# Sums of squares of queries and keys in two rounded products, three tiles later

## The edit

The squares are written by ScalarE as before, and a rounded copy of them as a second step (`square_high`). VectorE subtracts the copy from the squares and writes the rounded remainder (`square_low`). The product with the full-precision ones becomes two products with rounded ones, summed in the bank. The queries' sums move from inside the keys' second unit to behind it; the keys' sums move from behind the values' first unit to the last tile of the values' second, with `diff_out` now ahead of them.

```diff
+        square_high = sb("square_high", [2, TOK], F32R)
+        def square_low(n):
+            return sq_high[:, 2 * n:2 * n + 2, :]
...
             def diff_sums(n):
-                pe.wait_ge(*T.sq_ready.next())
+                pe.wait_ge(*T.squares_low.next())
                 sums_bank()
-                pe.matmul(sums[:, :], ones[:, :], flat(sq[n][:, :, :]), start=True, stop=True).then_inc(T.sums_ready.sem, 1)
+                pe.matmul(sums[:, :], ones_r[:, :], flat(square_high[:, :, :]), start=True, stop=False)
+                pe.matmul(sums[:, :], ones_r[:, :], flat(square_low(n)), start=False, stop=True).then_inc(T.sums_ready.sem, 1)
...
                     def in_k(n):
+                        if n == 1:
+                            diff_sums(0)
                         if live and n == 1:
                             turn_weights(wA)
...
                     def in_v(n):
-                        if n == 0:
-                            diff_sums(1)
-                            if live:
-                                diff_out()
+                        if live and n == 0:
+                            diff_out()
...
-                    pair(lambda k: xs[:, k, :], before=lambda k: diff_sums(0) if k == UK + 1 else None, after=in_k)
-                    pair(lambda k: xs[:, k, :], after=in_v, tokens_out=True)
+                    pair(lambda k: xs[:, k, :], after=in_k)
+                    pair(lambda k: xs[:, k, :], before=lambda k: diff_sums(1) if k == UK + 3 else None, after=in_v,
+                         tokens_out=True)
...
+            def head_squares(n):
+                f(sq[n][:, :, :], S[n][:, :, :], ACT.Square).then_inc(*T.act_step.one())
+                act.wait_ge(T.act_step.sem, T.act_step.now())
+                f(square_high[:, :, :], sq[n][:, :, :], ACT.Copy).then_inc(T.squares_high.sem, 1)
...
-                    squares_of(S[0], 0)
+                    head_squares(0)
...
-                    squares_of(S[1], 1)
+                    head_squares(1)
...
+            def squares_low(n):
+                dve.wait_ge(*T.squares_high.next())
+                tt(square_low(n), sq[n][:, :, :], square_high[:, :, :], ALU.subtract).then_inc(*T.squares_low.one())
...
                     if live:
                         diff_weights()
+                    squares_low(0)
                     split_units(1)
                     head_norm(qA, S[0], "a_q_norm_g_2")
...
                     evac(S[1][:, :, :], by="rows")
                     split_units(1)
+                    squares_low(1)
                     head_turn(qA, qturn)
                     head_norm(kA, S[1], "a_k_norm_g_2")
```

More of the change, by code:

```diff
@@ L201 @@
     "squares_summed", "turn_in", "out_squares", "gate_used", "gate_summed", "dve_step", "act_step", "store0", "store1",
-    "breaks_ready", "breaks_high", "stream_turned", "stream_rows", "rows_summed", "rows_out"]
+    "breaks_ready", "breaks_high", "stream_turned", "stream_rows", "rows_summed", "rows_out", "squares_high", "squares_low"]
 class Tallies:
@@ L218, in __init__ @@
          self.dve_step, self.act_step, self.store0, self.store1, self.breaks_ready, self.breaks_high,
-         self.stream_turned, self.stream_rows, self.rows_summed, self.rows_out, *slots) = [Tally(s) for s in sems]
+         self.stream_turned, self.stream_rows, self.rows_summed, self.rows_out, self.squares_high, self.squares_low, *slots) = [Tally(s) for s in sems]
         self.raw_in, self.unit_split = slots[:RING], slots[RING:]
@@ L230, in __init__ @@
                     self.gate_used, self.gate_summed, self.dve_step, self.act_step, self.store0, self.store1, self.breaks_ready, self.breaks_high,
-                    self.stream_turned, self.stream_rows, self.rows_summed, self.rows_out, *slots]
+                    self.stream_turned, self.stream_rows, self.rows_summed, self.rows_out, self.squares_high, self.squares_low, *slots]
     @contextmanager
@@ L1339, in _ @@
             residual_product(gates={0: 2, 10: 1, 14: 0}, order=OUT_ORDER)
-            T.sq_ready.n += KT // 2
             def diff_scores(c):
@@ L1366, in diff_out_sums @@
             def diff_out_sums():
-                T.sq_ready.n += 1
                 pe.wait_ge(*T.out_squares.next())
@@ L1396, in two_heads @@
                     pair(lambda k: xs[:, k, :], before=None if live else normed, after=in_q)
-                    pair(lambda k: xs[:, k, :], before=lambda k: diff_sums(0) if k == UK + 1 else None, after=in_k)
-                    pair(lambda k: xs[:, k, :], after=in_v, tokens_out=True)
+                    pair(lambda k: xs[:, k, :], after=in_k)
+                    pair(lambda k: xs[:, k, :], before=lambda k: diff_sums(1) if k == UK + 3 else None, after=in_v,
+                         tokens_out=True)
             two_heads(True)
-            with T.turns(pe, A_HEADS // 2 - 1, **splits(24), acc_read=6, heads_out=8, scores_read=4, sq_ready=6,
+            with T.turns(pe, A_HEADS // 2 - 1, **splits(24), acc_read=6, heads_out=8, scores_read=4, squares_low=4,
                          sums_read=6, mixed_read=2, weights_ready=2, turned_read=2, out_squares=2):
@@ L1936, in _ @@
             with T.turns(act, A_HEADS // 2 - 1, unit_used=24, acc_read=6, max_ready=4, scores_ready=4, scores_read=4,
-                         sums_ready=6, sums_read=6, turned_ready=2, turned_read=2, for_act=2, split_me=2, heads_out=8,
+                         sums_ready=6, sums_read=6, turned_ready=2, turned_read=2, for_act=2, split_me=2, heads_out=8, act_step=4,
                          raw_in0=6 * UNIT, raw_in1=6 * UNIT, raw_in2=6 * UNIT, raw_in3=6 * UNIT) as i:
@@ L2692, in diff_out @@
                     split_units(1)
-                dve.wait_ge(*T.sq_ready.next(3 if turn else 1))
+                dve.wait_ge(*T.sq_ready.next())
                 tt(sq[0][:, 0, :], sq[0][:, 0, :], sq[0][:, 1, :], ALU.add).then_inc(*T.out_squares.one())
@@ L2735, in two_heads @@
                     else:
-                        T.sq_ready.n += 2
                         head_turn(kA, kturn)
@@ L2745, in _ @@
                          weights_ready=2, rs_ready=6, heads_out=8, mixed_ready=2, mixed_read=2, for_act=2, split_me=2,
-                         hi_out=2, lo_out=2, dve_step=20, turn_in=128, sq_ready=6, out_squares=2) as i:
+                         hi_out=2, lo_out=2, dve_step=20, turn_in=128, sq_ready=2, out_squares=2, squares_high=4, squares_low=4) as i:
                 two_heads(False, i)
```

## What the kernel has to compute

```python
def _rmsnorm(x, g):
    xf = x.astype(jnp.float32)
    y = xf * lax.rsqrt(jnp.mean(xf * xf, axis=-1, keepdims=True) + EPS)
    return (y * g.astype(jnp.float32)).astype(x.dtype)

def _diff_attention(xn, w_qkv, q_g, k_g, lq1, lk1, lq2, lk2, subln_g, w_o, cos, sin, lambda_init):
    ...
    q = _apply_partial_rotary(_rmsnorm(q, q_g), cos, sin)
    k = _apply_partial_rotary(_rmsnorm(k, k_g), cos, sin)
    ...
        p = jax.nn.softmax(jnp.where(mask, sc, -jnp.inf), axis=-1)
        w = p[:, :, 0] - lam * p[:, :, 1]
        outs.append(jnp.einsum('bhqk,bkhe->bqhe', w.astype(v.dtype), v[:, :kend]))
    o = jnp.concatenate(outs, axis=1)
    o = _rmsnorm(o, subln_g) * (1.0 - lambda_init)
    return o.reshape(b, s, A_V_WIDTH) @ w_o
```

## The kernel as it stood

| | |
|---|---|
| time, median of 3 runs (lowest to highest) | 2581.22 us (2580.6 to 2581.53) |
| the profiled execution: its own time, and its span | 2579.94 us, 2578.1 us |
| TensorE (PE) busy | 2562.4 us, 99% of the span |
| VectorE (DVE) busy | 2014.8 us, 78% |
| ScalarE (ACT) busy | 1238.2 us, 48% |
| stretch of this attention's heads | about 433 to 716 us |
| in it: PE, DVE, ACT busy of 283 us | 281.84, 227.90, 153.03 us |

### One profiled run, no edit

How to read it: one execution, slowest core, us unless ns; L and a number is a source line. 1 busy time by engine, 2 the same in 40 slices (tenths; PEclk the granted TensorE clock), 3 DMA queues, 4 the chain that set the end, 5 groups by cost and what they waited for, 6 DMA issues and landing times.

```text
span 2578.1 us, 44837 instructions
## 1 busy us (share of the span) xinstructions
PE 2562.4 (99%) x15650; PEld 2330.6 (90%) x15650; DVE 2014.8 (78%) x2608; ACT 1238.2 (48%) x1580; POOL 5.7 (0%) x10
## 2 busy tenths in 40 slices
PE   9999999999999999999999999999999999999999
PEld 7898899888889999999999999989999999999998
DVE  6778887887888888768887776799888886688865
ACT  2135765555555444444445543466554444444443
POOL 0000000000000000000000000000000000000000
PEclk9999999999999999999999999999999999999999
DMA  9998566555556776666776666654667766667765
GB/s 350 400 334 264 183 214 194 173 168 181 168 169 199 201 197 199 202 203 198 201 203 194 201 206 199 195 161 132 195 197 202 202 197 202 197 200 201 204 211 162
DMA packets 697798, 532.41 MB, mean 207 GB/s; under 512 B 31789, under 2 KB 677743, under 8 KB 697327
## 3 DMA queue, kind: packets, MB, share of 16 engines
q1 hardware_dynamic: 693744, 525.83, 66.6%
q10 hardware_dynamic: 3967, 5.40, 0.6%
HBM read 525.90 MB, written 4.19 MB: 206 GB/s over the span
## 4 chain that ended last, share of the span: by engine, by line
PE 90%; DVE 5%; ACT 2%; DMA 1%; issue 1%; SPq 0%; DVEq 0%; ACTq 0%
PE acc L790 79%; PE acc L916 2%; DMA aring<-in_w_ada 1%; PE acc L928 1%; PE sums L1357 1%; PE mixed L1098 1%; DVE wr L2076 1%; DVE S L2086 1%; DVE w_split L2436 1%; PE turned L928 1%; DVE pro_ada L2150 0%; PE scores L1350 0%; PE sums L828 0%; DVE xc L2373 0%; ACT w_split L1658 0%
## 5 line engine op out<-in xcount | busy, mean ns | idle before, releaser
L790 PE MATMUL acc<-stream,wr 128*128 128x512 f32 (+1 forms) x7680 | 1277.1, 328 | 1.3 <-DVE wr L2076 1.3
L790 PEld LDWEIGHTS acc<-stream,wr 128*128 128x128 f32 x7680 | 1158.7, 191 | 107.0 <-issue 3.8
L2076 DVE TENSOR_TENSOR wr<-raw,wr 128x1024 fp32r<-128x1024 f32 x832 | 992.6, 1221 | 279.2 <-ACT wr L1533 271.6
L1533 ACT ACTIVATE wr<-raw 128x1024 fp32r<-128x1024 f32 x832 | 866.0, 1055 | 610.3 <-PE acc L790 573.1
L790 PE MATMUL acc<-ys,wr 128*128 128x512 f32 (+1 forms) x4264 | 704.7, 328 | 1.5 <-DVE wr L2076 1.3
L790 PEld LDWEIGHTS acc<-ys,wr 128*128 128x128 f32 x4264 | 642.4, 190 | 58.8 <-DVE wr L2076 2.5
L790 PE MATMUL acc<-wr,stream 128*128 128x512 f32 (+1 forms) x1024 | 171.5, 328 | 0.0
L790 PEld LDWEIGHTS acc<-wr,stream 128*128 128x128 f32 x1024 | 154.9, 191 | 13.8 <-issue 0.5
L1960 ACT ACTIVATE ffn_cv<-ffn_cv 128x256 f32<-128x256 f32 x88 | 36.8, 419 | 245.9 <-DVE ffn_cv L2773 245.9
L2086 DVE TENSOR_REDUCE ffn_ug<-acc 128x512 f32<-128x1024 f32 x88 | 107.8, 1224 | 7.7 <-PE acc L790 2.1
L2110 DVE TENSOR_TENSOR ys<-tmp,ys 128x256 f32 (+3 forms) x108 | 51.3, 475 | 76.1 <-ACT ys L1539 73.3
(11 more groups left out here) (420 smaller groups left out, 1860.1 us busy)
## 6 DMA issues: line engine op xcount, KB each, us to landing
raw<-in_ffn_w_up SPq DMA_DIRECT2D x704, 256.0 KB
raw<-in_ffn_w_down SPq DMA_DIRECT2D x160, 512.0 KB
raw<-in_a_w_qkv SPq DMA_DIRECT2D x96, 512.0 KB
raw<-in_b_w_kv SPq DMA_DIRECT2D x64, 512.0 KB
w<-in_w_in SPq DMA_DIRECT2D x48, 512.0 KB
aring<-in_w_ada SPq DMA_DIRECT2D x48, 512.0 KB, 9.9
raw<-in_w_ada SPq DMA_DIRECT2D x32, 512.0 KB, 5.4
raw<-in_w_out SPq DMA_DIRECT2D x32, 512.0 KB
```

The source lines that it names most:

```text
L790: mm = pe.matmul(*ops, start=first and ops is wide, stop=last and ops is wide)
L1533: f(half_of(0, s), raw[:, s, :], ACT.Copy)\
L2076: tt(half_of(1, s), raw[:, s, :], half_of(0, s), ALU.subtract).then_inc(T.unit_split[s].sem, 1)
```

## Timing with the edit

The kernel needs nearly the same time, 0.29% more.

The changed kernel took 2588.86 us (median of 11 runs, 2585.33 to 2591.47), the kernel before 2581.44 us (median of 11 runs beside them, 2580.2 to 2582.9). The ratio is 1.0029, with a 95% interval of 1.002 to 1.0037: slower by 0.2 to 0.37%. The profiled execution of the changed kernel took 2587.11 us, its span was 2585.3 us, 7.2 us over the span of before.

The account below looks back on a forecast made before the run. TensorE, busy for 99% of the span, was taken to bound the kernel. Seven heads 3.4 us longer in all and a first head gaining 1.4 us summed to +2 us: 2583 us, range 2573 to 2590.

Parts of the forecast that it names:

- A full-precision product takes 0.96 us, two rounded ones 0.43, 0.53 less: Squares' products on TensorE in the first attention: replacing each full-precision product saves 0.53 us, twice a head.
- The keys' product started 0.38 us late, and the later place takes that away: Keys' squares' product on TensorE: it started 0.38 us after its unit should have ended, a wait the move removes.
- Each of seven heads then waits 1.9 us: Heads carrying a previous head's output: its squares' sum ends near 535.46, TensorE would ask at 533.54, waiting 1.9 us.
- The copy and the subtraction fall into slack: Added copy and subtraction in the attention: claimed to fall where both engines, ScalarE and VectorE, have slack.
- The way to 2588 us that was named as the strongest: Copy and subtraction, some 0.7 us each, lie in the keys' norm chain: 0.7 us more in seven heads; no chance given.
- From the keys' norm the chain goes through a split, the copy, the squares and their sum: VectorE and ScalarE, in order from the keys' norm, reach the previous output's squares' sum, moving from 533.22 to near 535.46.
- The first head gains 1.4 us: First of the attention's eight heads: it carries no previous head, so has no such wait and gains 1.4 us.
- A head that waits loses 0.48 us, and nothing else changes: Seven heads carrying a previous head: each gains 1.44 us and loses 1.92, so 0.48 longer, 3.4 us in seven.

## Looking back

### Why the prediction was right, and which step missed

The prediction was a kernel slightly slower, 2583 us in a range of 2573 to 2590. The time was 2588.86 us: the direction and the range held, the range by 1.1 us at its upper end, and the size was 7.4 us instead of 2. The outcome, slower by over 0.2%, had been given a chance of 0.29; the likeliest one, within 0.2%, didn't come. The main cause of the slower kernel is the wait that it foresaw. TensorE stands, seven times, in all 12.1 us, for the sum of the squares of the previous head's output, because that sum hangs, in VectorE's and ScalarE's program order, on the keys' norm, and that on the keys' sums, which now come later. Moving the two products alone, with no other part of the change, gave the same 12.1 us of waits and 2593.2 us. With the change whole but the keys' sums three tiles earlier the waits were 0.2 us and the time 2579.64 us; with the output squared ahead of the keys' roots, 2.8 us and 2577.93 us.

Point by point:

- *A full-precision product takes 0.96 us, two rounded ones 0.43, 0.53 less.* Nearly. The two rounded products of the keys run from 527.08 to 527.55, 0.47 us. The stretch of a head with the queries' product (second scores to turned weights) went from 9.72 to 9.20 us where nothing else disturbed it; with the full-precision product moved alone it took 9.60, so about 0.40 us is the rounding and 0.12 the place. The Trainium skill (FP8 and Floating Point Precision, TensorE Precision Notes) counts four passes of the array for a true float32 product; the traces agree roughly, 0.96 us at the old place and 0.86 at the new one against 0.24 for one rounded product.
- *The keys' product started 0.38 us late, and the later place takes that away.* Right: the moved products wait for nothing.
- *Each of seven heads then waits 1.9 us.* Nearly: the first such wait is 1.6 us, the others 1.75 by the matmuls' records and 2.04 by the weight loads', and the values' stretch is 1.09 us longer net, where 1.92 less 0.91 was forecast.
- *The copy and the subtraction fall into slack.* Right: taking both out left the wait at 12.1 us. The way to 2588 us that was named as the strongest, that they lie in the chain, gave nearly the measured time and isn't what happened; its 0.7 us a head is also only one of the two operations that it names, both would make 1.4.
- *From the keys' norm the chain goes through a split, the copy, the squares and their sum.* Its length was right, 5.67 us before and after, since it was read as a whole. Left out was what stands between the squares and their sum: the rounding of the next unit of weights and the remainder that VectorE takes of it (532.60 to 534.81). With the output squared ahead of the keys' roots the trace shows the sum still behind this remainder, and 2.8 us of waits were left.
- *The first head gains 1.4 us.* It gained 1.12 us.
- *A head that waits loses 0.48 us, and nothing else changes.* This is the step that failed. The second head lost 0.70 and each of the next six 0.95 on average, 6.42 us in seven where 3.4 were forecast; and the last head's attention, which was counted as unchanged, lost 1.14. Of the 3.0 us more in the seven heads about 1.7 lie between the product with the output's squares and the second scores of the next head (a head has two sets of scores, one for each of its queries, and TensorE writes them one after the other to the same place): 9.16 to 9.17 us before; after, 9.27 in the first of six heads and 9.48 to 9.50 in the other five. Where this stretch is split matters little: the first scores came 3.15 or 3.31 us behind the product and the second ones 9.48 to 9.50 in either case. What sets them is that ScalarE must first have read the earlier scores, and TensorE's weight loads waited for that in five heads and in the attention of the last (3.3 us in all; before, 0.7 us once). VectorE's work between the sum of squares and the maxima of the next scores takes as long as before (8.2 us against 8.3), but stands later against TensorE. Small further terms, such as 0.08 us a head in the values' stretch, weren't traced.

The late order can be read between the scores of one head. Before (start us, us, engine, line):

```profile
572.24 0.59 PE L1370 MATMUL sums<-sq,ones 128*128 128x256 f32 x2
...
575.29 0.39 PE L1350 MATMUL scores<-two_k,two_q 128*128 128x128 f32 x2
...
578.67 0.61 DVE L2478 TENSOR_REDUCE small<-scores 128x1 f32<-128x128 f32 x2
...
580.24 0.20 ACT L1751 ACTIVATION_READ_ACCUMULATOR two_p<-scores,small 128x1 f32 x1
...
581.40 0.39 PE L1350 MATMUL scores<-two_k,two_q 128*128 128x128 f32 x2
```

After:

```profile
573.90 0.69 PE L1374 MATMUL sums<-sq,ones 128*128 128x256 f32 x2 [1.75 <-DVE sq L2704]
...
577.21 0.39 PE L1354 MATMUL scores<-two_k,two_q 128*128 128x128 f32 x2
...
581.57 0.61 DVE L2488 TENSOR_REDUCE small<-scores 128x1 f32<-128x128 f32 x2
...
583.13 0.20 ACT L1756 ACTIVATION_READ_ACCUMULATOR two_p<-scores,small 128x1 f32 x1
...
583.38 0.30 PEld L1354 LDWEIGHTS scores<-two_k,two_q 128*128 128x128 f32 x2 [0.19 <-ACT two_p L1756]
583.39 0.49 PE L1354 MATMUL scores<-two_k,two_q 128*128 128x128 f32 x2
```

VectorE looks for the maxima 4.36 us after the scores instead of 3.38. ScalarE has read the bank that holds the scores 0.96 us before TensorE writes the second scores into it before the change, and 0.06 us before it after. Counted from the start of the product with the squares, the read ended after 8.20 us before and after 9.43 now: 1.23 us later, against a slack of 0.96. So it is the used-up slack, and not the wait itself, that makes the second scores late. Two runs bear this out: with the keys' sums three tiles earlier TensorE waited only 0.2 us for the squares, with the output squared ahead of the keys' roots 2.8 us, and in both the second scores still came 9.43 to 9.50 us behind the product in five heads. In the last head the second scores stand closer behind the first, 4.06 us before against 6.12 in the others, and their wait went from 0.4 to 1.5 us.

The attention became 6.44 us longer. In the seven heads that wait, about 4.7 us are the waits less what was gained, and about 1.7 the stretch to the second scores; the last head's 1.14 is offset by the first head's gain. The slack of 0.96 us stood in the trace of before, so a forecast that followed VectorE past the wait could have found the late second scores.

No kernel was run with the rounded products at the old places. What rounding is worth at the new places is read from the changed kernel against the moved products alone: 4.3 us less by the medians (the intervals of the two ratios overlap), 5.6 us by the spans of the two profiled executions.

### What to carry to other kernels

A product that is moved to a place where it no longer waits moves everything behind it as well. Follow its result through the in-order programs of the other engines to the next thing that the bounding engine asks for, and compare with the slack there: 1.3 us here, against a chain that began 2.0 us later while TensorE came to ask sooner. Then follow it once more, past the wait: the same late engine can make the next exchange late too, even where the wait itself has been taken away, as the second scores showed (0.96 us of slack, 1.23 us later). Where the tied work has no data in common, reorder it ahead of the moved result, as squaring the previous head's output ahead of the keys' roots did for 10.9 us; with that the change as a whole came out 0.07 to 0.26% faster than the kernel before.

### What the runs showed of the hardware that was not expected

In one execution TensorE's clock fell right after one of these short waits. In the profiled run of the changed kernel without the remainder, with one rounded product at each new place, one head's first unit ran slowly behind a wait of 1.75 us by the matmuls' records (2.04 by the weight loads'). Stretches of that run (us, busy us (instructions) of each engine, granted clock, DMA share, GB/s):

```profile
571.00:573.50 2.50, 0.79 (x6) 0.46 (x4) 1.65 (x3) 1.76 (x2) 0.00 (x0) 1.00 0.58 188
574.10:576.70 2.60, 2.60 (x10) 2.27 (x10) 2.57 (x4) 1.84 (x3) 0.00 (x0) 0.59 0.62 200
576.70:578.50 1.80, 1.80 (x8) 1.56 (x8) 1.76 (x4) 0.63 (x1) 0.00 (x0) 0.64 0.40 88
578.50:580.00 1.50, 1.50 (x12) 1.29 (x11) 1.07 (x3) 1.06 (x1) 0.00 (x0) 1.00 0.69 243
```

TensorE was granted 0.59 and 0.64 of its clock on average in the two stretches behind the wait, and 0.50 from 575.0 to 577.5 us, so it ran mostly at 1.2 instead of 2.4 GHz. From the output's squares to the next scores it took 4.97 us instead of 3.15. The Trainium skill (TensorE: Matmul & The Clock Gate, What's actually happening) gives these two levels, the lower one when TensorE is idle or cold, the higher one when it is busy. The trace agrees on the two levels; the means in between come from stretches that hold both. After the other six waits of that run the clock stayed at 1.00, as it did through the attention in the profiled run of the changed kernel, so that such a wait lowers the clock is not shown.

The clock isn't what made the changed kernel slower: in its profiled execution the attention was 6.44 us longer at a granted clock of 1.00. It may widen the spread. Over the changed kernel's 11 runs the mean granted clock was 1.0 in the fastest (2585.33 us, still 3.9 us over the median of before) and 0.998 in the three slowest (2590.25 to 2591.47 us). With the products moved alone it was the other way round, the two runs at 1.0 being about 1 us slower than the two at 0.999. Where the clock fell in the runs without a trace isn't known.
